# Squares of the residual kept in the normalised block's buffer and summed by a GpSimd tree, with the normalisation moved and split

### What does this kernel compute?

```python
def rms_norm(x, g):
    xf = x.astype(jnp.float32)
    y = xf * lax.rsqrt(jnp.mean(xf * xf, axis=-1, keepdims=True) + EPS)
    return (y * g.astype(jnp.float32)).astype(x.dtype)

def hybrid_layer(x, ...):
    h = rms_norm(x, norm1)
    z = h @ w_in
    ...
    x = x + merged @ w_out
    h = rms_norm(x, norm2)
    x = x + (jax.nn.silu(h @ w_gate) * (h @ w_up)) @ w_down
    return x

def reference(x, ...):
    for l in range(DEPTH):
        x = hybrid_layer(x, ...)
    return rms_norm(x, final_norm)
```

### What was edited?

Squares are written into H[:, b], where the normalised block will lie, in place of SQ and SQE, so that a block's squares no longer wait for the sum of the block before. GpSimd adds them as a tree, 4 + 2 + 1 additions, to one tile instead of four, and `stat` has one matmul instead of four for the norms n = 1 to 3 and for the first three blocks of n = 4 (the first norm, and the last block of the last one, keep eight matmuls and no GpSimd additions). `stat` for a block stands after output tile 3 of the next block instead of tile 1, and its `apply` is cut into four parts of two tiles, which follow output tiles 4 to 7. For the last block of n = 1 and 3, `stat` and an uncut `apply` come one `up` tile later. The spill or store of a block follows its last part.

```diff
--- before.py
+++ after.py
@@ -366,13 +366,11 @@
         for k, b in enumerate(ORD):
             for dp in range(8):
                 put("w_out", l, b, dp)
-                if dp == 1 and k:
+                if dp == 3 and k:
                     put("stat", 2 * l + 1, ORD[k - 1])
-                    put("apply", 2 * l + 1, ORD[k - 1])
-                if dp == 1:
-                    put("square", 2 * l + 1, b, 0)
-                if dp:
-                    put("square", 2 * l + 1, b, dp)
+                if dp > 3 and k:
+                    put("apply", 2 * l + 1, ORD[k - 1], dp - 4)
+                put("square", 2 * l + 1, b, dp)
                 if k == 3 and dp % 2:
                     freed(slot_no(l, "wo", dp // 2), "w_out", l, b, dp)
         gen = iter(())
@@ -382,7 +380,7 @@
                 for f in range(2):
                     for b in ORD[:3]:
                         put("up", l, ci, f, b)
-                        if f == 0 and b == ORD[0]:
+                        if f == 0 and b == ORD[1]:
                             put("stat", 2 * l + 1, ORD[3])
                             put("apply", 2 * l + 1, ORD[3])
                 if l + 1 < NL:
@@ -407,14 +405,13 @@
         for b in range(NB):
             for dp in range(8):
                 put("down", l, 2, b, dp)
-                if dp == 1 and b:
+                if dp == 3 and b:
                     put("stat", 2 * l + 2, b - 1)
-                    put("apply", 2 * l + 2, b - 1)
-                    put("spill" if l + 1 < NL else "store", b - 1)
-                if dp == 1:
-                    put("square", 2 * l + 2, b, 0)
-                if dp:
-                    put("square", 2 * l + 2, b, dp)
+                if dp > 3 and b:
+                    put("apply", 2 * l + 2, b - 1, dp - 4)
+                    if dp == 7:
+                        put("spill" if l + 1 < NL else "store", b - 1)
+                put("square", 2 * l + 2, b, dp)
         for s in range(FCHUNKS[2][1] // 2):
             freed(slot_no(l, "d", FCHUNKS[2][0] // 2 + s), "down", l, 2, 3, 7)
     put("stat", 4, 3)
@@ -538,8 +535,6 @@
 
     STG = [at("stg%d" % i, [4, 512], BF16, o_x + o) for i, o in enumerate((0, 4096, 32768, 36864, 8192, 12288, 40960))]
 
-    SQ = at("sq", [8, 512], BF16, o_rb)
-    SQE = at("sqe", [8, 512], BF16, o_slot + 4 * 4096)
     RS = [at("rs%d" % i, [512], F32, o_rb + 8192 + 2048 * i) for i in range(2)]
     SGF = [at("sgf%d" % i, [512], F32, o_rb + 12288 + 2048 * i) for i in range(2)]
 
@@ -604,14 +599,6 @@
             return t.sem, t.at(0)
         return V.sem, V.at("w_out", n // 2, b, kt) if n % 2 else V.at("down", n // 2 - 1, 2, b, kt)
 
-    def prev_stat(n, b):
-
-        seq = (0, 1, 2, 3) if n % 2 == 0 else ORD
-        k = seq.index(b)
-        if k:
-            return n, seq[k - 1]
-        return None if n < 1 else (n - 1, (0, 1, 2, 3)[-1] if (n - 1) % 2 == 0 else ORD[-1])
-
     def prev_rs(n, b):
 
         seq = [(nn, bb) for nn in range(n + 1) for bb in ((0, 1, 2, 3) if nn % 2 == 0 else ORD)
@@ -660,10 +647,6 @@
     k9 = IDX[:, 0:9].unsqueeze(1).to_broadcast([128, 16, 9])
     GA, GB, GC = GT3
     G2 = [x[:, :].rearrange("p a b c -> p (a b c)")[:, 0:256].rearrange("p (a b) -> p a b", a=16) for x in GT3]
-
-    def squared(n, b):
-
-        return SQE if n == 0 and b % 2 else SQ
 
     def free_x(l, b):
 
@@ -856,10 +839,16 @@
                 e.dma_start(out=s_k[:, i:i + 2].rearrange("p i j t -> p (i j) t"), in_=ZT[:, :]).then_inc(t.sem, t.tick())
 
         def square(n, b, kt):
-            if paired(n, b) and kt % 2:
-                e.wait_ge(A.sem, A.at("square", n, b, kt))
-                e.tensor_tensor(out=SQ[:, kt - 1], in0=SQ[:, kt - 1], in1=SQ[:, kt], op=ALU.add
-                                ).then_inc(G.sem, G.tick("pair", n, b))
+            if not paired(n, b) or kt % 2 == 0:
+                return
+            e.wait_ge(A.sem, A.at("square", n, b, kt))
+            e.tensor_tensor(out=H[:, b, kt - 1], in0=H[:, b, kt - 1], in1=H[:, b, kt], op=ALU.add).then_inc(G.sem, G.tick())
+            for w in (2, 4):
+                if (kt + 1) % (2 * w) == 0:
+                    lo = kt + 1 - 2 * w
+                    e.wait_ge(G.sem, G.n)
+                    e.tensor_tensor(out=H[:, b, lo], in0=H[:, b, lo], in1=H[:, b, lo + w], op=ALU.add
+                                    ).then_inc(G.sem, G.tick("pair", n, b))
 
         def load(n, key):
             t = ds("slot%d" % (n % NSLOT))
@@ -934,7 +923,7 @@
             e.wait_ge(A.sem, A.at("square", n, b, 7))
             if paired(n, b):
                 e.wait_ge(G.sem, G.at("pair", n, b))
-            chain(ps[:, i], [(ONESB[:, :], squared(n, b)[:, kt]) for kt in range(0, KT, 2 if paired(n, b) else 1)]).then_inc(P.sem, P.tick("stat", n, b))
+            chain(ps[:, i], [(ONESB[:, :], H[:, b, kt]) for kt in range(0, KT, KT if paired(n, b) else 1)]).then_inc(P.sem, P.tick("stat", n, b))
 
         def proj(key, n, m, b, h_of=None, slot_new=False):
             i = oldest()
@@ -1273,16 +1262,13 @@
 
         def square(n, b, kt):
             if kt == 0:
-                had = prev_stat(n, b)
-                if n == 0:
-                    had = (0, b - 2) if b > 1 else None
-                if had:
-                    e.wait_ge(P.sem, P.at("stat", *had))
-                if n == 2 and b == 0:
-                    e.wait_ge(ds("k_out").sem, ds("k_out").at(1))
+                if n % 2:
+                    e.wait_ge(P.sem, P.at("gate", n // 2, 7, 3, 2))
+                elif n:
+                    e.wait_ge(P.sem, P.at("upu", n // 2 - 1, 2, FCHUNKS[2][1] - 1, 3))
             if n or kt % 2 == 0:
                 e.wait_ge(*x_sem(n, b, kt))
-            e.activation(out=squared(n, b)[:, kt], in_=X[:, b, kt], func=AF.Square).then_inc(A.sem, A.tick("square", n, b, kt))
+            e.activation(out=H[:, b, kt], in_=X[:, b, kt], func=AF.Square).then_inc(A.sem, A.tick("square", n, b, kt))
 
         def stat(n, b):
             rs = RS[b % 2][:, :]
@@ -1600,10 +1586,11 @@
             tt(KS[:, 4 * h:4 * h + 4, 0:16], i[:, :, 0:16], KD[:, 4 * h:4 * h + 4], ALU.add
                ).then_inc(V.sem, V.tick("k0", l, h))
 
-        def apply(n, b):
+        def apply(n, b, part=None):
             gain = norm_gain(n)
-            e.wait_ge(A.sem, A.at("rs", n, b))
-            for kt in range(KT):
+            if not part:
+                e.wait_ge(A.sem, A.at("rs", n, b))
+            for kt in range(KT) if part is None else (2 * part, 2 * part + 1):
                 stt(X[:, b, kt] if n == 4 else H[:, b, kt], X[:, b, kt], col(gain + kt), RS[b % 2][:, :], ALU.mult,
                     ALU.mult).then_inc(V.sem, V.tick("apply", n, b))
 
```

### What did one profiled run look like?

How to read it: one execution, slowest core, us unless ns; L and a number is a source line. 1 busy time by engine, 2 the same in 40 slices (tenths; PEclk the granted TensorE clock), 3 DMA queues, 4 the chain that set the end, 5 groups by cost and what they waited for, 6 DMA issues and landing times.

```text
span 2047.5 us, 29195 instructions; the slowest of 8 cores (2032.8 to 2047.5 us)
## 1 busy us (share of the span) xinstructions
PE 1968.0 (96%) x10484; PEld 889.2 (43%) x10484; DVE 997.8 (49%) x1437; ACT 629.7 (31%) x1040; POOL 156.1 (8%) x226
## 2 busy tenths in 40 slices
PE   4899999999999999999999999999999999999996
PEld 1444444444444444444444444444444444444442
DVE  7769664444554445432453886444446223133236
ACT  7423672222333102221332258222224110101123
POOL 1000000000220000000220000000012000000011
PEclk9888899999999999999999999999999999999998
DMA  8747541212432124232276674212252220413103
GB/s 226 154 92 132 123 102 33 42 23 40 144 61 44 31 42 74 62 73 42 88 199 120 142 160 84 66 21 42 41 145 42 42 42 5 68 32 52 31 11 165
DMA packets 80107, 160.52 MB, mean 78 GB/s; under 512 B 17632, under 2 KB 50784, under 8 KB 77152
## 3 DMA queue, kind: packets, MB, share of 16 engines
q0 software_dynamic: 22352, 80.19, 23.3%
q1 hardware_dynamic: 55056, 77.41, 12.9%
q10 hardware_dynamic: 2560, 1.05, 0.3%
HBM read 195.68 MB, written 27.39 MB: 109 GB/s over the span
## 4 chain that ended last, share of the span: by engine, by line
PE 86%; DVE 7%; ACT 2%; issue 2%; ACTq 1%; POOL 1%; DMA 0%; DVEq 0%; POOLq 0%
PE ps L924 82%; DVE tmp L1453 2%; PE ps L1083 2%; DVE h L1456 2%; ACTq L1314 1%; PE ps L1063 1%; POOL sq L861 1%; DVE tmp L1677 1%; ACT sq L1285 1%; DVE x L1456 1%; DVE hprev L1453 1%; PE ps L1098 0%; PE ps L1010 0%; ACT stg L1305 0%; DVE gt L1453 0%
## 5 line engine op out<-in xcount | busy, mean ns | idle before, releaser
L924 PE MATMUL ps<-h,slot 128*128 128x512 bf16 x5376 | 1216.9, 383 | 12.8 <-ACT stg L1305 5.3
L924 PEld LDWEIGHTS ps<-h,slot 128*128 128x128 bf16 x5376 | 528.9, 99 | 661.2 <-issue 76.4
L1453 DVE TENSOR_TENSOR actb<-ps,sgf 128x512 bf16<-128x512 f32 x176 | 121.5, 691 | 416.1 <-PE ps L924 396.1
L924 PE MATMUL ps<-actb,slot 128*128 128x512 bf16 x1408 | 305.9, 379 | 0.0
L1435 ACT ACTIVATE sgf<-ps 128x512 f32<-128x512 f32 x176 | 105.0, 597 | 628.3 <-PE ps L924 621.8
L1456 DVE SCALAR_TENSOR_TENSOR acc<-gt,ps 128x512 f32<-128x512 f32 x180 | 123.3, 687 | 238.3 <-PE ps L924 235.2
L1428 ACT ACTIVATE gt<-ps,hb 128x512 f32<-128x512 f32 x192 | 131.1, 687 | 333.0 <-PE ps L924 333.0
L924 PEld LDWEIGHTS ps<-actb,slot 128*128 128x128 bf16 x1408 | 137.8, 98 | 166.1
L867 POOL DMA_DIRECT2D slot<-wts x144 | 76.4, 533 | 1565.4 <-PE ps L924 1430.1
L1453 DVE TENSOR_TENSOR x<-ps,x 128x512 f32<-128x512 f32 x192 | 129.8, 688 | 130.4 <-PE ps L924 130.4
L1285 ACT ACTIVATE sq<-x 128x512 bf16<-128x512 f32 x144 | 85.5, 625 | 124.4 <-DVE x L1456 65.7
(11 more groups left out here) (142 smaller groups left out, 1054.0 us busy)
## 6 DMA issues: line engine op xcount, KB each, us to landing
slot<-wts POOLq DMA_DIRECT2D x150, 512.0 KB, 6.6
x<-xT SPq DMA_DIRECT2D x16, 512.0 KB, 17.3
x<-xT SPq DMA_DIRECT2D x4, 2048.0 KB, 15.4
x_mid<-x SPq DMA_DIRECT2D x4, 2048.0 KB, 8.6
x<-x_mid SPq DMA_DIRECT2D x4, 2048.0 KB, 18.5
outT<-x SPq DMA_DIRECT2D x4, 2048.0 KB, 6.5
uc<-stg SPq DMA_DIRECT2D x64, 64.0 KB, 5.5
hc<-stg SPq DMA_DIRECT2D x32, 128.0 KB, 3.1
```

What stands on the lines that cost most here:

```text
L924: ins = e.matmul(out, lhsT=a, rhs=b, start=k == 0, stop=k == len(pairs) - 1)
L1453: return e.tensor_tensor(out=out, in0=a, in1=b, op=op)
```

### What were the times without the change?

| what | value |
|---|---|
| median of 3 runs (lowest to highest) | 2049.79 us (2049.38 to 2057.26) |
| profiled execution: its time, its span | 2049.47 us, 2047.5 us |
| spans of the eight cores | 2032.8 to 2047.5 us |
| mean granted TensorE clock of the cores | 0.975 to 0.989 |
| busy: TensorE matmuls / VectorE / ScalarE / GpSimd | 96% / 49% / 31% / 8% |
| chain that ended last: share of TensorE / VectorE / ScalarE | 86% / 7% / 2% |
| eviction of one w_out tile on VectorE (64 of them), mean | 681 ns |
| square of one tile on ScalarE (144), mean | 625 ns |
| normalisation of one tile to bfloat16 on VectorE (128), mean | 806 ns |
| addition of two tiles of squares on GpSimd (60), mean | 1190 ns |

### What was predicted before the run?

TensorE was taken to bound the kernel in w_out and down. Savings of 16.2 us (matmuls and old waits) against 17.6 us of new waits and 1 us at the end gave about +2 us; forecast 2051 us, range 2036 to 2062.

### Faster or slower?

The kernel needs nearly the same time, 0.3% more.

The changed kernel takes 2056.8 us in the median, the kernel before, timed beside it, 2050.31 us. The ratio is 1.003, with a 95% interval of 1.0016 to 1.0045: about 6 us slower (3 to 9). The ratios and the times of the experiments are of executions in which no die fell to a clearly lower clock; for the experiments the mean span of cores 4 to 7, over all executions that spared these cores, is given too, because the other four cores were granted a lower clock in many. The changed kernel was not timed beside the experiments; each is compared with the kernel before, which was.

A forecast was written before the change was run, and what follows sets the result against it.

The forecast's parts named there:

- The saving of 9.7 us: In w_out and down, 15 sums cut from four matmuls to one save TensorE 0.65 us each, 9.7 us.
- New waits of 17.6 us at 11 sums: TensorE waits some 1.6 us at each of 11 sums with an applied block before them: 8.5 us needed against four tiles, 6.9.
- a start of a block's last eviction that is 2.8 us late: VectorE alternating evictions and normalisation in tiles 4 to 7 lags about 1 us; with overlapping additions, about 2.8 us.
- The price of an overlap: Normalisation beside a GpSimd addition: eight tiles take 6.28 us against 5.39, so each overlap holds VectorE up by 0.9 us.
- The strongest other way: Overlaps fall elsewhere and the sums find their squares ready, leaving 2035 us; chance of faster overall 0.26.
- The step that missed: Adding up the whole kernel's terms: -16.2 + 17.6 + 1 = about +2 us, no change that matters.
- The end: At the kernel's end the last eviction lags, adding 1 us.

### Why the prediction held: the waits, and what came on top of them

The main cause: the change shortened 15 sums (TensorE's matmuls that add a block's squares over partitions) from four matmuls to one, which saves 9.7 us, and TensorE then waited longer for the squares than it had saved. Its waits for GpSimd went from 6.5 us (6 times) to 17.3 us (11 times), because normalisation on VectorE and additions on GpSimd held each other up. With the reciprocal root read from a PSUM bank, and all else as changed, the waits went to zero and the ratio to the kernel before from 1.003 to 0.9976. The added waits less the saving make +1.1 us; most of the rest came with them, as a fall of TensorE's clock behind some of the waits (2.8 us a core on the mean), a little more lost at each wait than its listed length, and a longer wait for the last squares.

- **The saving of 9.7 us** (15 sums, 0.65 us each) was right: a sum holds TensorE for 0.22 us after the change, where it held it for 0.86 us.
- **New waits of 17.6 us at 11 sums** were forecast; 17.3 us at 11 sums were measured. That the totals meet so closely is in part luck. The forecast had 1.6 us at every sum; the first of these waits in each norm took 2.2 us, the others 1.5 to 1.7, and two (0.40 and 0.21 us) were short because a fall of the clock before them had slowed TensorE down. It worked from a start of a block's last eviction that is 2.8 us late; in the block looked at it is 3.3 us. With the root in PSUM it is 1.0 us, the lag that alternating evictions and normalisation cost by themselves.
- **The price of an overlap** was read from one pair of stretches of the kernel before, 6.28 and 5.39 us for eight tiles, 0.9 us for an addition beside them. After the change, groups of two tiles took 2.31 and 2.64 us in place of 1.40, 0.9 and 1.2 us more. Over all eight cores a normalised tile took 1131 ns with an addition beside it and 743 ns without, and an addition 1355 ns with such a tile beside it and 1152 ns without; with the root in PSUM the tile took 740 ns and the addition 1153 ns beside each other. Evictions, with one operand in PSUM, took 683 ns beside an addition. The Trainium skill, SBUF — State Buffer, section "Who interferes with whom", names this: a VectorE instruction with two SBUF inputs contends with a GpSimd instruction that reads SBUF, and one with at most one SBUF input, outside the 2-port perf modes, does not. These traces agree on both halves: beside an addition, X and the root both in SBUF gave 1131 ns, X in SBUF and the root in PSUM 740 ns.
- **The strongest other way**, that the sums find their squares ready, did not come; the kernel with the root in PSUM shows what it is worth: a mean span of 2024.4 us on four cores where the kernel before had 2035.8, 11.4 us less, with 3.0 us lost in a wait of its own.
- **The step that missed is the sum.** Its terms came to +2 us (the 2051 us that were forecast are 1 us under that), and about +6 us (3 to 9) were measured, inside the range. The stretches between the norms add up to +5.0 us. Two terms were left out. First, the clock: 13 times on the eight cores TensorE ran at 1.2 GHz for 3.4 us after a wait of 2.2 us, which is 1.7 us each time and 2.8 us a core on the mean. Second, a wait costs more than its listed length, because it is listed from the end of a matmul of 0.38 us, where the stream makes one each 0.2157 us: from the end of one sum of the second norm to the start of the next are 16.18 us, of which 64 matmuls take 13.80 and 2.38 are left, where the profile lists a wait of 2.20. That is about 0.18 us a wait, 0.8 us for the 4.5 more of them that a core has on the mean. The end was put at +1 us and cost 0.6 (the last wait for squares 2.25 us, before 1.67). So -9.7 + 10.8 + 0.8 + 0.6 + 2.8 = +5.3 us, against 5.0 in the stretches; the 0.3 us between them were not settled.
- **The tree brings the waits, and the later place of the sum shortens them too little.** Without the upper two levels of the tree, the later sum and the cut normalisation left no wait at all. With the tree and the order of work of before, the sum after tile 1, the waits were 40.6 us and the ratio 1.0177. So the later place was needed by the tree, and fell short of it by 1.5 to 2.2 us at most sums that had an applied block before them.

### What carries over to other kernels?

Before work goes to GpSimd, see what VectorE does at that time: here an instruction with two operands in SBUF and a GpSimd addition held each other up, and one operand left in PSUM set both free. Moving matmuls off TensorE gains only if the replacement's whole chain, from the last producer through every addition, fits into the tiles that lie between; count the lag of the last producer too. A wait of TensorE is worth its listed length and a little more (0.18 us here), and a longer one can take its clock as well: here waits of 2.2 us did in 13 of 32 cases, those of 1.2 us in none.

### What did the runs show of the hardware?

- ScalarE wrote the root into the PSUM bank of the sum, and VectorE read it there at 739 ns a tile; the tiles of the same kernel that read the root from SBUF, with no addition beside them, took 745 ns.
- In the changed kernel the first wait of a norm, 2.2 us, was followed, within 1.3 us of its end, by 3.4 us at 1.2 GHz in 13 of 32 cases (four norms on eight cores), seven of them in the last norm; in the other 19 it was not, nor did any of the waits of 0.9 to 1.2 us in the kernel before have this behind it.
- A fall of the clock also gave time back: after each of the 13 the next such wait was 0.53 us or less, and after the 19 it was 1.5 us, as the slower matmuls leave the additions more time. From norm 1 to norm 2 the three cores with a fall took 466.0 us and the other five 465.4, so that of the 1.7 us 0.6 remained.
